# The first two gate/up pairs from rows without the shift, and the second token block's norm behind the seventh pair

## The chip, the cores and the metric

One Trainium2 chip, 8 cores, one program on all of them; each core works on a piece of 1024 tokens and reads all the weights. The time is that of the slowest core, in microseconds of the device. A core has TensorE (PE, matmuls, with PEld for the loading of weights), VectorE (DVE), ScalarE (ACT), GpSimd (POOL, which here mostly issues transfers), SyncE (SP, which issues the others) and 16 DMA engines.

## The reference

A trunk of two layers; each has a SwiGLU feed-forward step, a mixer and a second feed-forward step. Only the head of the first step matters here:

```python
def modulate(h, shift, scale):
    return h * (1 + scale[:, None, :]) + shift[:, None, :]

def swiglu(h, w_gate, w_up, w_down):
    return (jax.nn.silu(h @ w_gate) * (h @ w_up)) @ w_down

mod = (s_cond @ prm['w_ada'][l] + prm['b_ada'][l]).reshape(-1, N_MOD, D_MODEL)
hh = modulate(rms_norm(x, g[0]), mod[:, 0], mod[:, 1])
x = x + 0.5 * mod[:, 2][:, None, :] * swiglu(hh, prm['ffn1_gate'][l], prm['ffn1_up'][l], prm['ffn1_down'][l])
```

D_MODEL is 1024 and the feed-forward width D_FF 2816. `mod` needs a product of the condition with `w_ada`, of which 18 slabs of 512 columns make one layer: slabs 0 and 1 are the shift of the first step, 2 and 3 its scale.

## The kernel before, in words

Everything is held transposed, with the 1024 channels as 8 rows of 128 partitions and the 1024 tokens as two blocks t = 0 and 1 of 512 columns. X holds the tokens in f32, H the normed and modulated rows in bf16, HID the 22 rows of the hidden layer.

The first step's gate and up products (`ffn` of the matmul program, matmuls on L381) go in 44 pairs, each 8 matmuls for a gate and 8 for an up row of 128 hidden channels and one block. `PAIRS` sets the order: pairs 0 to 7 are hidden rows 0 to 7 of block 0, pairs 8 to 15 the same rows of block 1, and then both blocks in turn. ScalarE takes silu of the gate (`silu`), VectorE multiplies it with the up product into HID (`hidden`). The gate banks alternate by the pair's number, and a pair waits for silu and product of the pair two before it.

Weights come as slabs of 1 MB (bf16; read as f32 and cast by the transfer) into a ring of four slots: a modulation slab (wada), or a gate/up slab (wgu), which serves two hidden rows. In this text f0, f1, f2 and f3 are the first gate/up slabs: f0 is for pairs 0 and 1 (and 8 and 9), f1 for 2 and 3, f2 for 4 and 5, f3 for 6 and 7. `LOADS` is the order in which GpSimd issues them; a load waits until the use before it in its slot is over. Before, it is scale, scale, shift, shift, f0, f1, f2, f3, and then four pieces of the down weights WD. SyncE issues X of block 0 at the start, and X of block 1 when f0 has landed.

A modulation slab is multiplied on TensorE by 32 matmuls of one column (`ada`, L391), and VectorE adds its bias into MOD; the scale goes into COEF with the norm's weight.

The norm of a block: ScalarE squares the 8 rows of X (`square`), TensorE sums them by 8 matmuls with a matrix of ones (`ss`, L411), ScalarE makes the reciprocal root by a logarithm and an exponential (`rsqrt`, which needs another function table than silu and square do), VectorE multiplies X by it (`normed`, three buffers), ScalarE applies scale and shift into H (`hmod`). A matmul of a block's first pair waits for each row of H by itself. In block 1, ScalarE squares four rows before and four after silu of pair 4, the sums stand behind pair 4 on TensorE, and the rows of H are made in three parts between the silus of pairs 5, 6 and 7.

ScalarE's operations all have L821 (a helper), VectorE's L1058, L1061 and L1065; they are told apart by what they read and write: SCR<-X is a square, SCR<-pp a silu, SCR<-pp,SM the logarithm, H<-SCR a modulated row, HID<-SCR,pp a product, SCR<-X,SCR a normed row.

Of the kernel before, what the change touches and what calls it, by code (L numbers as in the profile page):

```python
# [7 lines left out]
F32 = mybir.dt.float32  # L8
# [25 lines left out]
for _n in LEAD:  # L34
# [4 lines left out]


ADA_PRO = [(0, 2), (0, 3), (0, 0), (0, 1)]
ADA_GU = {0: {14: (0, 4), 20: (0, 5)},
          1: {10: (0, 16), 15: (0, 17), 20: (1, 2), 25: (1, 3), 30: (1, 0), 35: (1, 1)},
          2: {8: (1, 8), 16: (1, 9), 24: (1, 6), 32: (1, 7), 36: (1, 10)},
# [86 lines left out]
def ada_uses(ls):  # L131
    return [("a",) + x for x in ls]
# [7 lines left out]
            ("a", 0, 14), ("in", "QK1"), ("bt", 2), ("a", 0, 15), ("a", 0, 12), ("a", 0, 13), ("bt", 3), ("out", 0, 0),  # L140
            ("out", 0, 1)]
FOU_LOADS = ada_uses(ADA_FOU) + [("out", 1, 0), ("out", 1, 1)]
LOADS = ada_uses(ADA_PRO) + ffn_uses(0) + MIX_LOADS + ffn_uses(1) + ffn_uses(2) + FOU_LOADS + ffn_uses(3)
DONE = ada_uses(ADA_PRO) + ffn_done(0) + MIX_DONE + ffn_done(1) + ffn_done(2) + FOU_LOADS + ffn_done(3)
DONE_AT = {use: i for i, use in enumerate(DONE)}

# [23 lines left out]
def build():  # L170
# [29 lines left out]
    def sb(name, shape, dt):  # L200
        return es.enter_context(nc.sbuf_tensor(name, list(shape), dt))
# [10 lines left out]
    PAR = sb("PAR", [128, NPAR], F32)  # L212
    SC = sb("SC", [128, 8], BF16)
    SCF = sb("SCF", [128, 8], F32)
    MOD = sb("MOD", [128, 2, 9, 8], F32)
    COEF = sb("COEF", [128, 2, 3, 2, 8], F32)
    SM = sb("SM", [128, 64], F32)
# [5 lines left out]
    def view(flat, off_kib, shape, dt):  # L223
# [4 lines left out]
        if len(shape) > 1:  # L228
# [33 lines left out]
    XC = [view(wdr, 32 + 4 * i, [T], F32) for i in range(2)]  # L262
    T2 = [view(wdr, 40, [T], F32), view(hid, 25, [T], F32), view(hid, 39, [T], F32), view(hid, 35, [T], F32),
          view(wdr, 40, [T], F32), view(hid, 25, [T], F32), XC[0], XC[1]]

    AB = view(hid, 0, [8, 4, 288], BF16)
    ABM = view(hid, 0, [8, 4 * 288], BF16)
# [46 lines left out]
    def wm(jj, j):  # L314
# [14 lines left out]
    s_gm, s_um, s_sg, s_hid, s_dn, s_xup = (sem("gate_mm"), sem("up_mm"), sem("silu"), sem("hid"),  # L329
                                            sem("down_mm"), sem("x_ffn"))  # L330
    s_yo = sem("y_out")

    s_xbm, s_vm, s_gbm, s_bdm, s_qm, s_qss = (sem("xb_mm"), sem("v_mm"), sem("gb_mm"), sem("bd_mm"), sem("qk_mm"),
                                              sem("qk_ss"))
# [16 lines left out]

    ADDED = (2, 3, 6, 7, 8, 9)
    SS_END = list(np.cumsum([0] + [1 if b in ADDED else 8 for b in range(12)]).tolist())

    def given_up(use):

# [14 lines left out]
    def pe_program(e):  # L371
# [41 lines left out]
        def ss_added(b):  # L413
# [4 lines left out]
            q.wait_ge(s_sqa, 7 * ADDED.index(b) + 7)  # L418
            e.matmul(PS[6 + b % 2], ONESB[:], SQS, start=True, stop=True).then_inc(s_ss, 1)

        def ffn(fi):
            l, sub = fi // 2, (fi % 2) * 2
            b1 = NORM[l, sub] + 1
            for p, (f, t) in enumerate(PAIRS[fi]):
                pair = fi * NP + p
                filled(("f", fi, f // 2))
                w = RING[:, SLOT["f", fi, f // 2]]
                cols = slice((f % 2) * 128, (f % 2) * 128 + 128)
                pg = (pair % 2) * 2
                q.wait_ge(s_sg, pair - 1)  # L430
                mm8(PS[pg], w[:, 0:8], cols, t, s_gm, 8 * (b1 - 1 + t))
                if p == 0 and fi in (1, 3):
                    for c in range(6, 8):
                        ss(b1, c)
                q.wait_ge(s_hid, pair - 1)
                mm8(PS[pg + 1], w[:, 8:16], cols, t, s_um)
                if p == 4 and fi == 0:
                    for c in range(8):
                        ss(b1, c)
                if p == 0 and fi == 2:  # L440
                    ss_added(b1)
                if p - 6 in ADA_GU[fi]:
                    q.wait_ge(s_rs, 2 * b1 + 1)
                    ada_sum(*ADA_GU[fi][p - 6])
            q.wait_ge(s_wd, 16 * NG * (fi + 1))
            nb = NORM[(0, 1) if fi == 0 else (1, 0) if fi == 1 else (1, 1)] if fi < 3 else None
            for t in range(2):
                for d in range(8):
                    g = fi * 16 + t * 8 + d
                    q.wait_ge(s_xup, g - 1)  # L450
                    if fi == 1 and g < 18:
                        q.wait_ge(s_ox, 16)
                    for f in range(NF):
                        q.wait_ge(s_hid, fi * NP + POS[fi][f, t] + 1)
                        ins = e.matmul(PS[4 + g % 2], WD[:, f, d * 128:(d + 1) * 128], HID[:, f, tk(t)],  # L455
                                       start=f == 0, stop=f == NF - 1)
                    ins.then_inc(s_dn, 1)
                    if fi < 3:
                        if t == 0 and fi == 0 and d in ADA_DN[fi]:
                            ada(*ADA_DN[fi][d])  # L460
                        if t == 0 and fi > 0 and d - 4 in ADA_DN[fi]:
                            ada_sum(*ADA_DN[fi][d - 4])
                        if d == 0 and t == 1:
                            ss_added(nb)
# [329 lines left out]
        q.wait_ge(s_dsu, DSU_RDY)  # L794
        for c in range(8):
            ss(0, c)
        for ls in ADA_PRO[1:]:
            ada(*ls)
        ffn(0)
        mixer0()  # L800
        ffn(1)
# [10 lines left out]
    def act_program(e):  # L812
# [37 lines left out]
        def silu(pair):  # L850
            q.wait_ge(s_gm, pair + 1)
            q.wait_ge(s_hid, pair - 1)
            act(SG[pair % 2], PS[(pair % 2) * 2], AF.Silu).then_inc(s_sg, 1)

        def ffn(fi):
            l, sub = fi // 2, (fi % 2) * 2
            p0 = fi * NP
            n = 0
            if fi == 0:
                for p in range(4):  # L860
                    silu(p)
                for c in range(4):
                    square(1, c, s_x[1], 16)
                silu(4)
                for c in range(4, 8):
                    square(1, c, s_x[1], 16)
                n = 5
            rsqrt(NORM[l, sub] + 1)
            silu(p0 + n)
            hmod(l, sub, 1, 0, 3)  # L870
            silu(p0 + n + 1)
            hmod(l, sub, 1, 3, 6)
            silu(p0 + n + 2)
            hmod(l, sub, 1, 6, 8)
            for p in range(n + 3, NP):
                silu(p0 + p)
            if fi == 3:
                return
            nl, nsub = ((0, 1), (1, 0), (1, 1))[fi]
            nb = NORM[nl, nsub]  # L880
            for d in range(8):
                square(nb, d, s_xup, fi * 16 + d + 1)
            square(nb + 1, 0, s_xup, fi * 16 + 9)
            rsqrt(nb)
            q.wait_ge(s_um, (fi + 1) * NP)
            for d in range(1, 8):
                square(nb + 1, d, s_xup, fi * 16 + 9 + d)
                if d in (1, 2):
                    hmod(nl, nsub, 0, 4 * (d - 1), 4 * d)
# [151 lines left out]
        for c in range(8):  # L1041
            square(0, c, s_x[0], 16)
        rsqrt(0)
        hmod(0, 0, 0, 0, 8)
        ffn(0)
        mixer0()
        ffn(1)
# [6 lines left out]
    def dve_program(e):  # L1054
# [90 lines left out]
        def hidden(fi, p):  # L1145
            pair = fi * NP + p
            f, t = PAIRS[fi][p]
            q.wait_ge(s_sg, pair + 1)
            q.wait_ge(s_um, pair + 1)
            tt_(HID[:, f, tk(t)], SG[pair % 2], PS[(pair % 2) * 2 + 1], ALU.mult).then_inc(s_hid, 1)  # L1150

        def ffn(fi):
# [4 lines left out]
                q.wait_ge(s_ao, NI)  # L1157
            if fi == 3:
                q.wait_ge(s_fm, 26)
            n = 5 if fi == 0 else 0  # L1160
            for p in range(n):
                hidden(fi, p)
            normed(b1, 0, 3)
            hidden(fi, n)
            normed(b1, 3, 6)
            hidden(fi, n + 1)
            normed(b1, 6, 8)
            for p in range(n + 2, NP):
                hidden(fi, p)
                for p0, ls in ADA_GU[fi].items():  # L1170
                    if p0 <= p < p0 + 4:
                        ada_add(*ls, 2 * (p - p0), 2 * (p - p0) + 2)
                    if p == p0 + 4:
                        ada_parts(*ls)
                    if p == p0 + 6:
                        ada(*ls)
# [307 lines left out]
        setup()  # L1484
        ada(*ADA_PRO[0])
        ada(*ADA_PRO[1])
        normed(0, 0, 3)
        ada(*ADA_PRO[2])
        ada(*ADA_PRO[3])
        normed(0, 3, 8)  # L1490
        ffn(0)
        mixer0()
        ffn(1)
# [6 lines left out]
    def pool_program(e):  # L1500
# [27 lines left out]

        def ffn(fi):
            for use in ffn_uses(fi):  # L1530
                load(use)
                if fi == 0 and use[0] == "f" and 3 <= use[2] < 8:
                    for i in ((0, 1, 2, 3), (4, 5), (6, 7), (8, 9), (10,))[use[2] - 3]:
                        load_down(fi, i)
                    if use[2] == 7:
                        e.dma_start(out=BD[:], in_=bd_d).then_inc(s_bd, 16)
                if fi > 0 and use[0] == "f" and 1 <= use[2] < 10:
                    for i in ((0,), (1,), (2,), (3,), (4,), (5,), (6,), (7, 8), (9, 10))[use[2] - 1]:
                        load_down(fi, i)

        for use in ada_uses(ADA_PRO):
            load(use)
        ffn(0)
        def v_bf16(tt):
# [72 lines left out]
    def sp_program(e):  # L1617
# [1 line left out]
        e.dma_start(out=PAR[:], in_=par_d).then_inc(s_par, 16)  # L1619
        e.dma_start(out=X[:, 0], in_=xin[0]).then_inc(s_x[0], 16)  # L1620
        e.dma_start(out=SB2[:], in_=sb2_d).then_inc(s_sb2, 16)
        q.wait_ge(s_ring[SLOT["f", 0, 0]], FULL["f", 0, 0])
        e.dma_start(out=X[:, 1], in_=xin[1]).then_inc(s_x[1], 16)
        def keys_out(u):
            q.wait_ge(s_qw, 2 * u + 2)
# [227 lines left out]
```

## Time and profile before

| | us |
|---|---|
| median of 2 timed runs (1309.68 and 1351.39) | 1330.54 |
| profiled execution | 1307.9 |
| its span, first to last instruction, slowest core (core 3) | 1306.4 |
| spans of the 8 cores | 1296.6 to 1306.4 |
| busy: TensorE, VectorE, ScalarE | 1207.0, 557.7, 418.2 |

The rows below are of the profiled execution, and all of core 3 unless they name another core. A time is counted from the start of the span.

### The profile page before, as it was taken

How to read it: one execution, taken by the hardware profiler on the slowest of the kernel's cores; microseconds unless marked ns; L12 is line 12 of the kernel's file. 1: busy time of each engine (PE TensorE's matmuls, PEld its weight loads, DVE VectorE, ACT ScalarE, POOL GpSimd, SP SyncE). 2: the span in 40 equal slices, each digit the busy share in tenths (PEclk: the TensorE clock that was granted, in tenths of full speed). 3: DMA queues.
4: the chain of work that ended last, by engine and by line, in shares of the span. 5: the costliest groups of instructions: out<-in, count | busy, mean ns of one | idle time of the engine just before them, and what ended most of it. 6: DMA issues, size and time to landing. Idle time of an engine off the chain costs nothing.

```text
span 1306.4 us, 17481 instructions; the slowest of 8 cores (1296.6 to 1306.4 us)
## 1 busy us (share of the span) xinstructions
PE 1207.0 (92%) x6414; PEld 560.9 (43%) x6414; DVE 557.7 (43%) x840; ACT 418.2 (32%) x598; POOL 118.6 (9%) x170
## 2 busy tenths in 40 slices
PE   1599999999796689999899999999997999999999
PEld 1244444444342344444344444444444444444444
DVE  1133412345985665355536434445634354422111
ACT  3351111237775875411111341111134253111100
POOL 1001000012351010001100001000000000010000
PEclk8799999999897889999999999999997999999999
DMA  9969966414425278589981069897316335893011
GB/s 185 203 108 163 172 114 114 77 17 99 106 48 93 53 126 146 93 139 153 172 157 26 1 103 159 156 170 142 67 27 175 54 69 93 159 146 64 17 57 57
DMA packets 27938, 139.75 MB, mean 107 GB/s; under 512 B 5072, under 2 KB 5328, under 8 KB 15952
## 3 DMA queue, kind: packets, MB, share of 16 engines
q0 software_dynamic: 22096, 121.12, 54.1%
q1 hardware_dynamic: 5760, 17.52, 3.8%
q8 instruction: 53, 0.87, 0.3%
q14 instruction: 29, 0.24, 0.1%
HBM read 251.33 MB, written 8.40 MB: 199 GB/s over the span
## 4 chain that ended last, share of the span: by engine, by line
PE 82%; DMA 7%; ACT 4%; DVE 3%; issue 3%; POOL 0%; DVEq 0%; ACTq 0%; POOLq 0%
PE pp L381 44%; PE pp L455 23%; DMA RING<-wgu 5%; PE pp L484 4%; DMA RING<-wada 2%; PE pp L758 2%; ACT SCR L821 2%; PE pp L645 1%; PE pp L622 1%; PE pp L554 1%; PE pp L533 1%; PE pp L508 1%; ACT H L821 1%; PE pp L391 1%; PE pp L628 1%
## 5 line engine op out<-in xcount | busy, mean ns | idle before, releaser
L381 PE MATMUL pp<-H,RING 128*128 128x512 bf16 x2880 | 633.4, 382 | 16.3 <-DMA RING<-wgu 14.5
L381 PEld LDWEIGHTS pp<-H,RING 128*128 128x128 bf16 x2880 | 282.0, 98 | 358.8 <-issue 28.9
L821 ACT ACTIVATE SCR<-pp 128x512 f32<-128x512 f32 (+1 forms) x226 | 150.6, 668 | 515.2 <-PE pp L381 468.2
L455 PE MATMUL pp<-HID,WD 128*128 128x512 bf16 x1408 | 306.3, 379 | 0.0
L1058 DVE TENSOR_TENSOR HID<-SCR,pp 128x512 bf16<-128x512 f32 x176 | 121.0, 688 | 359.9 <-PE pp L381 354.5
L455 PEld LDWEIGHTS pp<-HID,WD 128*128 128x128 bf16 x1408 | 137.2, 98 | 164.2
L1061 DVE SCALAR_TENSOR_TENSOR X<-pp,COEF,X 128x512 f32<-128x512 f32 x96 | 71.9, 751 | 215.6 <-PE pp L455 191.5
L821 ACT ACTIVATE SCR<-X 128x512 bf16<-128x512 f32 (+1 forms) x96 | 58.8, 625 | 219.1 <-DVE X L1061 187.2
L1061 DVE SCALAR_TENSOR_TENSOR SCR<-RING,SCF,SCR 128x512 f32<-128x512 bf16 x133 | 99.6, 749 | 8.7 <-DVE SCR L1061 0.5
L821 ACT ACTIVATE H<-SCR,MOD,COEF 128x512 bf16<-128x512 f32 x96 | 71.7, 805 | 20.5 <-DVE MOD L1058 14.0
L1058 DVE TENSOR_TENSOR SCR<-X,SCR 128x512 f32<-128x512 f32 x96 | 62.2, 687 | 20.9 <-ACT SCR L821 19.3
L1517 POOL DMA_DIRECT2D RING<-wgu x44 | 23.5, 534 | 387.3 <-PE pp L381 253.0
L391 PE MATMUL pp<-SC,RING 128*128 128x1 bf16 x544 | 16.4, 164 | 35.1 <-DMA RING<-wada 31.5
L1517 POOL DMA_DIRECT2D RING<-wada x36 | 20.0, 556 | 311.9 <-PE pp L381 229.1
L622 PE MATMUL pp<-RING,SB 128*128 128x256 bf16 (+1 forms) x160 | 25.1, 290 | 23.5 <-DVE HID L1343 12.2
L1058 DVE TENSOR_TENSOR SCR<-SCR 128x512 f32<-128x512 f32 (+1 forms) x61 | 41.9, 686 | 4.8 <-ACT SCR L821 2.5
L484 PE MATMUL pp<-H,RING 128*128 128x512 bf16 x160 | 39.4, 379 | 0.0
L645 PE MATMUL pp<-SCR,HID 128*128 128x256 bf16 (+1 forms) x224 | 34.2, 282 | 0.3 <-DVE HID L1058 0.3
L1527 POOL DMA_DIRECT2D WD<-wdn x44 | 23.5, 538 | 114.9 <-PE pp L455 76.1
L821 ACT ACT_TABLE_LOAD x22 | 28.2, 1283 | 15.7 <-PE pp L411 4.6
L391 PEld LDWEIGHTS pp<-SC,RING 128*128 128x128 bf16 x544 | 16.1, 99 | 38.1 <-issue 36.5
L554 PE MATMUL pp<-H,RING 128*128 128x512 bf16 x128 | 32.2, 391 | 0.1
(108 smaller groups left out, 649.3 us busy)
## 6 DMA issues: line engine op xcount, KB each, us to landing
RING<-wgu POOLq DMA_DIRECT2D x44, 1024.0 KB, 13.5
RING<-wada POOLq DMA_DIRECT2D x36, 1024.0 KB, 10.9
WD<-wdn POOLq DMA_DIRECT2D x44, 512.0 KB, 16.3
RING<-win POOLq DMA_DIRECT2D x5, 1024.0 KB, 9.1
X<-xin SPq DMA_DIRECT2D x2, 2048.0 KB, 15.7
RING<-wout POOLq DMA_DIRECT2D x4, 1024.0 KB, 9.7
yout<-X SPq DMA_DIRECT2D x16, 256.0 KB, 2.0
RING<-btab POOLq DMA_DIRECT2D x4, 896.0 KB, 8.9
```

The costliest lines, as they stand in the source:

```text
L381: ins = e.matmul(out, wv[:, k, cols], H[:, k, tk(t)], start=k == 0, stop=k == 7)
L391: ins = e.matmul(PS[ADA_PS.get((l, s), 7)][:, cc:cc + 1], w[:, k, cc * 128:(cc + 1) * 128], SC[:, k:k + 1], start=k == 0, stop=k == 7)
L455: ins = e.matmul(PS[4 + g % 2], WD[:, f, d * 128:(d + 1) * 128], HID[:, f, tk(t)], start=f == 0, stop=f == NF - 1)
L484: ins = e.matmul(PS[OUT_PS[o]], w[:, k, (d % 4) * 128:(d % 4) * 128 + 128], mixed_rows(l, k, t), start=k == 0, stop=k == 7)
L554: ins = e.matmul(PS[QK_PP[u] * 2 + half], w[:, k, c0:c0 + 128], H[:, k, tk(t)], start=k == 0, stop=k == 7)
L622: e.matmul(S[:, h, a, cols], SB2[:, own, :], tb[:, h, var, e0 + cols.start:e0 + cols.stop], start=a == 0 and i == 0, stop=False)
L645: ins = e.matmul(PS[4 + ci % 2][:, h * 256 + cols.start:h * 256 + cols.stop], Vz[:, jt, j, h * 64:h * 64 + 128], EB[n % 3][:, h, a, cols], ...
L758: ins = e.matmul(PP[i % 2][:, tk(part)], AB[:, tt, g, part * 128:(part + 1) * 128], tab[:, tt, tk(tb)], start=tt == 0, stop=tt == 7)
L821: return e.activation(out=out, in_=in_, func=func, **kw)
L1058: return e.tensor_tensor(out=out, in0=in0, in1=in1, op=op)
L1061: return e.scalar_tensor_tensor(out=out, in0=in0, scalar=scalar, in1=in1, op0=op0, op1=op1)
L1517: e.dma_start(out=dst, in_=src).then_inc(s_ring[s], 16)
```

## The change

f0 is loaded third, ahead of the shift's two slabs. Pairs 0 and 1 are multiplied from rows that have the scale but not the shift: VectorE keeps the normed rows in XN (f32, in HID's space), ScalarE writes them scaled into H (`s_hp`). When the shift's slabs have been multiplied, 32 matmuls of one column (`shift_rows`) multiply the shift by the gate and up weights of these two pairs, and the four columns, BIA, go into the silu as its bias and into the product as an added scalar. VectorE writes the shifted rows of block 0 into H by 8 tensor_scalar operations, and the other pairs use those. Pair 0 uses banks 4 and 5, so that pair 2 doesn't wait for it.

In block 1 the squares stand behind the silus of pairs 4 and 5, the sums behind pair 6, and the rows of H in two parts, three ahead of the silu of pair 7 and five behind it. SyncE issues X of block 1 when f1 has landed, no longer f0.

```diff
-LOADS = ada_uses(ADA_PRO) + ffn_uses(0) + MIX_LOADS + ffn_uses(1) + ffn_uses(2) + FOU_LOADS + ffn_uses(3)
+LOADS = ada_uses(ADA_PRO[:2]) + ffn_uses(0)[:1] + ada_uses(ADA_PRO[2:]) + ffn_uses(0)[1:] + MIX_LOADS + ffn_uses(1) + ffn_uses(2) + FOU_LOADS + ffn_uses(3)
...
+        def shift_rows():
+
+            q.wait_ge(s_shb, 1)
+            q.wait_ge(s_rs, 1)
+            w = RING[:, SLOT["f", 0, 0]]
+            for i in range(2 * EARLY):
+                for k in range(8):
+                    ins = e.matmul(PS[6][:, i:i + 1], w[:, (i % 2) * 8 + k, (i // 2) * 128:(i // 2) * 128 + 128],
+                                   SHB[:, k:k + 1], start=k == 0, stop=k == 7)
+            ins.then_inc(s_bim, 1)
...
+                if pair < EARLY:
+                    for part, done in ((0, s_gm), (1, s_um)):
+                        for k in range(8):
+                            q.wait_ge(s_hp, k + 1)
+                            ins = e.matmul(PS[pg + part], w[:, part * 8 + k, cols], H[:, k, tk(0)], start=k == 0, stop=k == 7)
+                        ins.then_inc(done, 1)
+                    if pair == EARLY - 1:
+                        for ls in ADA_PRO[2:]:
+                            ada(*ls)
+                        shift_rows()
+                    continue
...
-                if p == 4 and fi == 0:
+                if p == 6 and fi == 0:
                     for c in range(8):
                         ss(b1, c)
...
             if fi == 0:
-                for p in range(4):
+                for p in range(5):
                     silu(p)
                 for c in range(4):
                     square(1, c, s_x[1], 16)
-                silu(4)
+                silu(5)
                 for c in range(4, 8):
                     square(1, c, s_x[1], 16)
-                n = 5
...
+                silu(6)
+                rsqrt(1)
+                hmod(0, 0, 1, 0, 3)
+                silu(7)
+                hmod(0, 0, 1, 3, 8)
+                n = 8
...
-        hmod(0, 0, 0, 0, 8)
+        q.wait_ge(s_coef, COEF_N[0, 0, "scale"])
+        for c in range(8):
+            q.wait_ge(s_tm, c + 1)
+            act(H[:, c, tk(0)], XN[:, c, :], AF.Identity, scale=scale_of(0, 0, c)).then_inc(s_hp, 1)
...
+            if pair < EARLY:
+                stt(HID[:, f, tk(t)], PS[pair_bank(pair) + 1], BIA[:, 2 * pair + 1:2 * pair + 2], SG[pair % 2], ALU.add,
+                    ALU.mult).then_inc(s_hid, 1)
+                return
...
+            if fi == 0:
+                for p in range(7):
+                    hidden(fi, p)
+                normed(b1, 0, 3)
+                hidden(fi, 7)
+                normed(b1, 3, 8)
...
+        q.wait_ge(s_adad, ADA_N[0, 1] + 1)
+        e.tensor_copy(out=SHB[:], in_=MOD[:, 0, 0, :]).then_inc(s_shb, 1)
+        q.wait_ge(s_um, EARLY)
+        q.wait_ge(s_tm, 8)
+        for c in range(8):
+            ts(H[:, c, tk(0)], XN[:, c, :], scale_of(0, 0, c), shift_of(0, 0, c), ALU.mult, ALU.add).then_inc(s_h, 1)
+        q.wait_ge(s_bim, 1)
+        e.tensor_copy(out=BIA[:], in_=PS[6][:, 0:2 * EARLY]).then_inc(s_bia, 1)
...
-        q.wait_ge(s_ring[SLOT["f", 0, 0]], FULL["f", 0, 0])
+        q.wait_ge(s_ring[SLOT["f", 0, 1]], FULL["f", 0, 1])
         e.dma_start(out=X[:, 1], in_=xin[1]).then_inc(s_x[1], 16)
```

TensorE's program at its head, before; SC is the condition, H the rows, pp a bank of sums, ONESB the ones:

```order
L391 MATMUL pp<-SC,RING 128x1 x32
L411 MATMUL pp<-SCR,ONESB 128x512 x8
L391 MATMUL pp<-SC,RING 128x1 x96
L381 MATMUL pp<-H,RING 128x512 x80
L411 MATMUL pp<-SCR,ONESB 128x512 x8
L381 MATMUL pp<-H,RING 128x512 x256
```

The same stretch in the change, where SHB is the shift in bf16:

```order
L402 MATMUL pp<-SC,RING 128x1 x32
L422 MATMUL pp<-SCR,ONESB 128x512 x8
L402 MATMUL pp<-SC,RING 128x1 x32
L456 MATMUL pp<-H,RING 128x512 x32
L402 MATMUL pp<-SC,RING 128x1 x64
L439 MATMUL pp<-SHB,RING 128x1 x32
L392 MATMUL pp<-H,RING 128x512 x80
L422 MATMUL pp<-SCR,ONESB 128x512 x8
L392 MATMUL pp<-H,RING 128x512 x224
```

The 32 matmuls of pairs 0 and 1 moved ahead of the shift's 64 one-column matmuls, 32 more follow those, and the second block's sums moved from behind pair 4 to behind pair 6.

ScalarE's program from the silus of the first pairs to those behind pair 7, before:

```order
L821 ACTIVATE SCR<-pp 128x512 x4
L821 ACTIVATE SCR<-X 128x512 x4
L821 ACTIVATE SCR<-pp 128x512
L821 ACTIVATE SCR<-X 128x512 x4
L821 ACTIVATE SCR<-pp,SM 128x512
L821 ACTIVATE SCR<-SCR 128x512
L821 ACTIVATE SCR<-pp 128x512
L821 ACTIVATE H<-SCR,MOD,COEF 128x512 x3
L821 ACTIVATE SCR<-pp 128x512
L821 ACTIVATE H<-SCR,MOD,COEF 128x512 x3
L821 ACTIVATE SCR<-pp 128x512
L821 ACTIVATE H<-SCR,MOD,COEF 128x512 x2
```

And in the change:

```order
L855 ACTIVATE SCR<-pp,BIA 128x512 x2
L855 ACTIVATE SCR<-pp 128x512 x3
L855 ACTIVATE SCR<-X 128x512 x4
L855 ACTIVATE SCR<-pp 128x512
L855 ACTIVATE SCR<-X 128x512 x4
L855 ACTIVATE SCR<-pp 128x512
L855 ACTIVATE SCR<-pp,SM 128x512
L855 ACTIVATE SCR<-SCR 128x512
L855 ACTIVATE H<-SCR,MOD,COEF 128x512 x3
L855 ACTIVATE SCR<-pp 128x512
L855 ACTIVATE H<-SCR,MOD,COEF 128x512 x5
```

The silus of pairs 5 and 6 moved ahead of the root, so that only the silu of pair 7 stands between the rows of H.

## Rows read from the trace of the kernel before

**Rows 1.** The cores: span and mean granted clock of TensorE.

```profile
core 3: 1306.4 us, clock 0.970
```

**Rows 2.** The page's part 4: the chain that ended last, by engine.

```profile
PE 82%; DMA 7%; ACT 4%; DVE 3%; issue 3%; POOL 0%; DVEq 0%; ACTq 0%; POOLq 0%
```

**Rows 3.** That chain in order of time, 0 to 80 us: start, length, what.

```profile
2.73 27.74 DMA RING<-wada
...
32.26 30.13 DMA RING<-wgu
```

**Rows 4.** TensorE's timeline, 0 to 160 us: start, length, what [idle before, releaser].

```profile
18.06 0.99 PE L391 MATMUL pp<-SC,RING 128*128 128x1 bf16 x32 [18.06 <-DMA RING<-wada]
...
30.73 0.99 PE L391 MATMUL pp<-SC,RING 128*128 128x1 bf16 x32 [5.12 <-DMA RING<-wada]
37.85 0.99 PE L391 MATMUL pp<-SC,RING 128*128 128x1 bf16 x32 [6.13 <-DMA RING<-wada]
43.43 15.29 PE L381 MATMUL pp<-H,RING 128*128 128x512 bf16 x64 [4.59 <-DMA RING<-wgu]
62.63 5.30 PE L381 MATMUL pp<-H,RING 128*128 128x512 bf16 x16 [3.91 <-DMA RING<-wgu]
67.77 1.89 PE L411 MATMUL pp<-SCR,ONESB 128*128 128x512 bf16 x8
69.50 55.42 PE L381 MATMUL pp<-H,RING 128*128 128x512 bf16 x256
```

**Rows 5.** Windows: busy time by engine; last granted clock, DMA share, GB/s written.

```profile
43.20:62.40 19.20, 15.29 (x64) 6.56 (x64) 3.24 (x5) 6.19 (x10) 0.00 (x0) 0.92 1.01 223
...
62.60:66.40 3.80, 3.77 (x11) 1.45 (x12) 0.00 (x0) 1.83 (x5) 0.00 (x0) 0.58 0.98 168
```

**Rows 6.** Issues of f3 and X (timeline), and each one's time to landing.

```profile
39.38 0.53 POOL L1517 DMA_DIRECT2D RING<-wgu  x1 [6.59 <-PE pp L391]
RING<-wgu POOLq DMA_DIRECT2D x1, 1024.0 KB, 28.9
43.26 0.33 SPq L1623 DMA_DIRECT2D X<-xin  x1
X<-xin SPq DMA_DIRECT2D x1, 2048.0 KB, 18.0
```

**Rows 7.** ScalarE's timeline, 61 to 81 us.

```profile
61.69 2.19 ACT L821 ACTIVATE SCR<-X 128x512 bf16<-128x512 f32 x4 [3.94 <-DMA X<-xin]
...
66.34 2.17 ACT L821 ACTIVATE SCR<-X 128x512 bf16<-128x512 f32 x4
69.74 1.28 ACT L821 ACT_TABLE_LOAD   x1 [1.23 <-PE pp L411]
...
72.46 1.28 ACT L821 ACT_TABLE_LOAD   x1
73.76 0.60 ACT L821 ACTIVATE SCR<-pp 128x512 f32<-128x512 f32 x1
74.25 2.21 ACT L821 ACTIVATE H<-SCR,MOD,COEF 128x512 bf16<-128x512 f32 x3
...
79.44 1.51 ACT L821 ACTIVATE H<-SCR,MOD,COEF 128x512 bf16<-128x512 f32 x2
```

**Rows 8.** VectorE's timeline, 72 to 75 us.

```profile
72.62 1.90 DVE L1058 TENSOR_TENSOR SCR<-X,SCR 128x512 f32<-128x512 f32 x3 [3.89 <-ACT SCR L821]
74.53 0.69 DVE L1058 TENSOR_TENSOR HID<-SCR,pp 128x512 bf16<-128x512 f32 x1
```

**Rows 9.** Groups by shape, VectorE, whole span: busy us, mean ns | idle before.

```profile
L1065 DVE TENSOR_SCALAR SCR<-RING,SCF 128x512 f32<-128x512 bf16 x19 | 9.1, 481 | 5.8 <-DMA RING<-wada 5.7
L1066 DVE TENSOR_SCALAR WD<-HID,PAR 128x1024 f32<-128x1024 f32 x1 | 2.1, 2097 | 0.0
```

**Rows 10.** TensorE's timeline of cores 0 and 5 at the same stall.

```profile
62.64 3.61 PE L381 MATMUL pp<-H,RING 128*128 128x512 bf16 x16 [3.26 <-DMA RING<-wgu]
63.29 5.30 PE L381 MATMUL pp<-H,RING 128*128 128x512 bf16 x16 [2.25 <-DMA RING<-wgu]
```

More of the change, by code:

```diff
@@ L41 @@
 ADA_PRO = [(0, 2), (0, 3), (0, 0), (0, 1)]
+EARLY = 2
 ADA_GU = {0: {14: (0, 4), 20: (0, 5)},
@@ L214, in build @@
     SCF = sb("SCF", [128, 8], F32)
+    SHB = sb("SHB", [128, 8], BF16)
+    BIA = sb("BIA", [128, 2 * EARLY], F32)
     MOD = sb("MOD", [128, 2, 9, 8], F32)
@@ L264, in build @@
           view(wdr, 40, [T], F32), view(hid, 25, [T], F32), XC[0], XC[1]]
+    XN = view(hid, 28, [8, 512], F32)
     AB = view(hid, 0, [8, 4, 288], BF16)
@@ L331, in build @@
     s_yo = sem("y_out")
+    s_hp, s_shb, s_bim, s_bia = sem("h_unshifted"), sem("shift_bf16"), sem("bias_mm"), sem("bias")
     s_xbm, s_vm, s_gbm, s_bdm, s_qm, s_qss = (sem("xb_mm"), sem("v_mm"), sem("gb_mm"), sem("bd_mm"), sem("qk_mm"),
@@ L353, in build, with pair_bank @@
     SS_END = list(np.cumsum([0] + [1 if b in ADDED else 8 for b in range(12)]).tolist())
+    def pair_bank(pair):
+        return 4 if pair == 0 else (pair % 2) * 2
     def given_up(use):
@@ L428, in ffn @@
                 cols = slice((f % 2) * 128, (f % 2) * 128 + 128)
-                pg = (pair % 2) * 2
-                q.wait_ge(s_sg, pair - 1)
+                pg = pair_bank(pair)
+                if pair < EARLY:
[9 more added lines that the diff above has]
+                    continue
+                if pair > EARLY:
+                    q.wait_ge(s_sg, pair - 1)
                 mm8(PS[pg], w[:, 0:8], cols, t, s_gm, 8 * (b1 - 1 + t))
@@ L434, in ffn @@
                         ss(b1, c)
-                q.wait_ge(s_hid, pair - 1)
+                if pair > EARLY:
+                    q.wait_ge(s_hid, pair - 1)
                 mm8(PS[pg + 1], w[:, 8:16], cols, t, s_um)
-                if p == 4 and fi == 0:
+                if p == 6 and fi == 0:
                     for c in range(8):
@@ L796, in pe_program @@
             ss(0, c)
-        for ls in ADA_PRO[1:]:
-            ada(*ls)
+        ada(*ADA_PRO[1])
         ffn(0)
@@ L852, in silu @@
             q.wait_ge(s_hid, pair - 1)
+            if pair < EARLY:
+                q.wait_ge(s_bia, 1)
+                act(SG[pair % 2], PS[pair_bank(pair)], AF.Silu, bias=BIA[:, 2 * pair:2 * pair + 1]).then_inc(s_sg, 1)
+                return
             act(SG[pair % 2], PS[(pair % 2) * 2], AF.Silu).then_inc(s_sg, 1)
@@ L857, in ffn @@
             p0 = fi * NP
-            n = 0
             if fi == 0:
-                for p in range(4):
+                for p in range(5):
                     silu(p)
@@ L863, in ffn @@
                     square(1, c, s_x[1], 16)
-                silu(4)
+                silu(5)
                 for c in range(4, 8):
                     square(1, c, s_x[1], 16)
-                n = 5
[L868 to L875, printed above, removed]
+                silu(6)
[4 more added lines that the diff above has]
+                n = 8
+            else:
+                rsqrt(NORM[l, sub] + 1)
+                silu(p0)
+                hmod(l, sub, 1, 0, 3)
+                silu(p0 + 1)
+                hmod(l, sub, 1, 3, 6)
+                silu(p0 + 2)
+                hmod(l, sub, 1, 6, 8)
+                n = 3
+            for p in range(n, NP):
                 silu(p0 + p)
@@ L1149, in hidden @@
             q.wait_ge(s_um, pair + 1)
+            if pair < EARLY:
+                stt(HID[:, f, tk(t)], PS[pair_bank(pair) + 1], BIA[:, 2 * pair + 1:2 * pair + 2], SG[pair % 2], ALU.add,
+                    ALU.mult).then_inc(s_hid, 1)
+                return
             tt_(HID[:, f, tk(t)], SG[pair % 2], PS[(pair % 2) * 2 + 1], ALU.mult).then_inc(s_hid, 1)
@@ L1159, in ffn @@
                 q.wait_ge(s_fm, 26)
[L1160 to L1168, printed above, removed]
+            if fi == 0:
[4 more added lines that the diff above has]
+                normed(b1, 3, 8)
+            else:
+                normed(b1, 0, 3)
+                hidden(fi, 0)
+                normed(b1, 3, 6)
+                hidden(fi, 1)
+                normed(b1, 6, 8)
+            for p in range(8 if fi == 0 else 2, NP):
                 hidden(fi, p)
@@ L1486, in dve_program @@
         ada(*ADA_PRO[1])
-        normed(0, 0, 3)
+        q.wait_ge(s_rs, 2)
+        for c in range(8):
+            tt_(XN[:, c, :], X[:, 0, c, :], RS[0], ALU.mult).then_inc(s_tm, 1)
         ada(*ADA_PRO[2])
         ada(*ADA_PRO[3])
-        normed(0, 3, 8)
+        q.wait_ge(s_adad, ADA_N[0, 1] + 1)
+        e.tensor_copy(out=SHB[:], in_=MOD[:, 0, 0, :]).then_inc(s_shb, 1)
+        q.wait_ge(s_um, EARLY)
+        q.wait_ge(s_tm, 8)
+        for c in range(8):
+            ts(H[:, c, tk(0)], XN[:, c, :], scale_of(0, 0, c), shift_of(0, 0, c), ALU.mult, ALU.add).then_inc(s_h, 1)
+        q.wait_ge(s_bim, 1)
+        e.tensor_copy(out=BIA[:], in_=PS[6][:, 0:2 * EARLY]).then_inc(s_bia, 1)
+        q.wait_ge(s_bia, 1)
         ffn(0)
@@ L1530, in ffn @@
             for use in ffn_uses(fi):
-                load(use)
+                if fi > 0 or use != ("f", 0, 0):
+                    load(use)
                 if fi == 0 and use[0] == "f" and 3 <= use[2] < 8:
@@ L1539, in ffn @@
                         load_down(fi, i)
-        for use in ada_uses(ADA_PRO):
+        for use in ada_uses(ADA_PRO[:2]) + [("f", 0, 0)] + ada_uses(ADA_PRO[2:]):
             load(use)
```

## The prediction

> **What bounds the kernel now.** I read the cores first: the profiled execution is that of the slowest core, span 1306.4 us at a granted clock of 0.970 [rows 1]. Then the chain that ended last: TensorE holds 82% of it, DMA 7% [rows 2]. So the work between is a row of matmuls, and what TensorE waits for at its head is the only thing that this change, which touches the first 90 us, can move. The chain of the first 80 us shows whose time that head is: 27.74 us of modulation slabs, then 30.13 us of gate/up slabs [rows 3]. From the start to 62.6 us the chain is DMA, with nearly nothing of TensorE on it.
>
> The timeline of TensorE says how the slabs come. The first modulation slab releases it at 18.06 us, the first gate/up slab (f0, for pairs 0 and 1) at 43.43: four gaps, (43.43 - 18.06) / 4 = 6.34 us a slab. The 64 matmuls of pairs 0 to 3 follow, then a wait of 3.91 us until 62.63 for slab f2 (pairs 4 and 5). Pair 4 ends, the 8 sums of the second token block take 67.77 to 69.50, and from 69.50 on 256 matmuls take 55.42 us, 3.46 us a pair, with no wait [rows 4]. Pair 8, the first of the second token block, so ends at 69.50 + 4 x 3.46 = 83.36. **This is the point I carry to the end**: behind it the work hangs together (slabs are requested as pairs finish), so what pair 8 loses or gains, the span does.
>
> The 16 DMA engines are full meanwhile: a share of 1.01 from 43.2 to 62.4 us and 0.98 behind it [rows 5]. A slab that is asked for earlier pushes another one back.
>
> **The change, part by part.**
>
> *f0 is asked for third instead of fifth.* By 6.34 us a slab it lands where the third slab did, at 30.73 [rows 4], and pairs 0 and 1 can run then: 32 matmuls, 6.9 us at full clock, and about 1.4 us more after the idle time, since 64 of them took 15.29 us at 43.43 where 64 x 0.2165 makes 13.86. They end near 39.1. Nothing is won yet: the shift's two slabs move back by one place, the last to 43.4. TensorE sits idle from 40.1 (after the first of them, 0.99 us for 32 one-column matmuls [rows 4]) to 43.4, then multiplies it and the bias, 32 more, until about 46; it then waits for f1.
>
> *f1 to f3.* All the bytes that stood ahead of f1 stand there still. f0 landed at 43.24 (the second block's input was issued at its landing, 43.26 [rows 6]); the slab in its place is now the shift's last, and f1 lands a slab later, 43.24 + 6.34 = 49.6. Only then is the input X of the second block issued: 6.3 us later than before. It takes 18.0 us beside slabs [rows 6], so it lands at 67.6. Before, f1, f2 and X shared the engines from 43.24 to 62.39 (19.15 us); now f2, f3 and X do, equal bytes, so f3 lands at 49.6 + 19.15 = 68.75. Before it landed at 39.38 + 28.9 = 68.3 [rows 6]: **the early pairs buy f3 nothing.** Pairs 2 and 3 run from 49.8, 6.9 us and 1.4 for the clock, to 58.1; f2 lands between 49.6 + 6.34 = 55.9 and one slab before f3, 62.4, so pairs 4 and 5 end between 65.0 and 69.3. I take the middle, and TensorE then waits for f3 until 69.0 (0.24 us from landing to start, as at 62.63).
>
> *The bias.* Eight extra products on VectorE go into the gap before f1, with the copies and the 32 one-column matmuls. A shifted row by tensor_scalar is bounded by 0.48 us (bf16 in) and 2.10 / 2 = 1.05 us (f32, twice the columns) [rows 9], nearest the second by type: 3.8 to 8.4 us from 44.9 on. At 1.05 the last row comes at 53.3, where the slow-clock matmul that wants it stands at 52.8: under 1 us, and f3 covers it. Cover gone, it would cost up to 2 us. Silu of pairs 0 and 1 then waits for the bias; only pair 3 stands behind that.
>
> *Squares and sums behind pair 6.* Here the price is. X lands at 67.6, its first square follows 0.43 us later (61.69 against 43.26 + 18.0); two groups of four squares (2.19 and 2.17 us) with a silu (0.60) between end at 73.0 [rows 7]. TensorE runs pair 6 from 69.0 to 72.45 and then the sums, 1.73 us: 74.18. That is 4.7 us later than before (69.50), though pair 6 itself starts 3.9 us earlier (before: 69.50 + 3.46 = 72.96). From there, by the durations of before [rows 7, 8]:
> - the table load starts 0.24 us later (69.74 against 69.50), load, logarithm and exponential take 2.72 (to the next load at 72.46): 77.14
> - the first product on VectorE: 0.17 us of wait and 0.69: 77.99
> - three rows of H on ScalarE, 2.21 us: 80.2
> - now the silu of pair 7, with its table load: 72.46 to 74.36 before, 1.90 us: 82.1
> - VectorE's product for pair 7, queued ahead of the five normed rows: 0.17 + 0.69, then the fourth normed row 0.69: 83.65
> - five rows of H at 0.74 us: 87.3
>
> TensorE has finished pair 7 at 74.18 + 3.46 = 77.64. It takes three rows of H, stands from 80.4 to 84.4, takes the other five as they come, and ends pair 8's gate at 87.5, its up product 1.73 us later: 89.3. Before, the rows came at 74.25 to 80.95, between three silus, under pairs 6 and 7 [rows 7], and nothing waited. The loss is 89.3 - 83.36 = **5.9 us**.
>
> To this comes the clock. After the stall at 62.63 pair 4 took 5.30 us instead of 3.46 on this core, +1.84 [rows 4]: the granted clock of that stretch is 0.58 of 2.4 GHz, most of it at 1.2 [rows 5]. The stall of 4 us inside pair 8 costs between nothing (five of its matmuls are paced by H) and 8 x 0.21 = 1.7 us for the up product; I take 0.7. In all **+6.6 us**.
>
> *Two rules weighed against the rows.* The silu's table load used to lie under pairs and now lies on the path; its row shows 1.28 us, with the silu 1.30 us behind its start [rows 7]. The Trainium skill (ScalarE: Activation LUTs, What ACT_TABLE_LOAD costs) gives about 2.66 us for every switch of sets, its drain with it; by that the two switches on this path would cost 2 x 1.38 = 2.8 us more, an estimate from that page, and the time would be 1317.3 us. The rows are of these very two switches and show no such drain, so it has no chance of its own.
>
> The other is the clock after a wait, and it is a rival (second, below): of eight cores three lost 1.7 us at the stall of 62.6 us and five did not; two rows show one of each [rows 10]. The Trainium skill (TensorE: Matmul & The Clock Gate, HAM oscillation) has the burst behind a DMA wait start at low clock every time. By that rule pair 6 pays too, as in that rival; by the rows it does on three cores of eight.
>
> **The time.** The profiled execution took 1307.9 us for a span of 1306.4; the two timed runs lie at 1309.68 and 1351.39, and their median, 1330.54, lies 22.6 above the profiled one. I forecast an execution like the profiled one and the run beside it: 1307.9 + 6.6 = 1314.5 us.
>
> **Rivals.**
> - *First, not slower: the early pairs pay.* Pair 8 could start at 77.6 instead of 79.9 if H were there: 1307.9 - 2.2 = 1305.7. For this X and f3 must both land some 6 us earlier, so f2, f3 and X in 13 us instead of 19.15, at 223 x 19.15 / 13 = 328 GB/s, where rows show 223 at best beside X [rows 5]. Nor does another share between the queues help: were X first, f3 would end last at 68.75, and the sums stand behind pair 6; were the slabs first, X would, and the squares with it. Break-even is 5.9 us of the 19.15.
> - *Second, more: the clock at both places.* Pair 6 starts after a wait of up to 4 us and pays 1.84; everything behind, the sums included, moves by it; pair 8's up product pays its 1.7. 5.9 + 1.84 + 1.7 = 9.4: 1317.3.
> - *Third, the change doesn't do what it says: pairs 0 and 1 don't come early*, because rows of H or f0 come late. For the path it is nearly nothing: 3.3 us of slack before the shift's last slab, 3.8 before f1, some more before f3. Then 1314.5 to 1316.
> - *Fourth: part of the loss comes back later*, where TensorE now waits for slabs and need not. Rows speak against it, since those slabs are issued when earlier pairs release their buffers, and so shift along; all of 3 us back would make 1311.5.
>
> **How the numbers follow.** Forecast 0.60, second rival 0.22, third 0.05, fourth 0.08, first 0.05. The unknowns inside the forecast: f1's slab gap (5.6 to 7.1 us in the single gaps), up to 1 us; the clock, -0.7 to +1; the difference of 1.8 us between the profiled execution and the run beside it. With the second and fourth rival, and the upper part of the first, the range is 1307 to 1321. Over 2% (26 us, about what a measurement of this kernel tells from no change) nothing here gives: the first pairs come at most 12.7 us earlier (43.43 - 30.73), and the dearest rival costs 9.4. Faster 0.01, within 2% 0.97, slower 0.02.
>
> **What would show it.** Right: pairs 0 and 1 near 31 to 39 us; f1's matmuls near 50; X issued there and landing at 67 to 68; pair 6 near 69; the sums near 74; in pair 8 a wait of TensorE for ScalarE's H between the third and fourth matmul, 4 us; the 35 pairs behind it unchanged. Wrong: pair 6 well before 68, or pair 8 without that wait, makes the first rival; the same pattern with pair 6 at 5.3 us makes the second.

## The result, and the profile after

| | before | after |
|---|---|---|
| median of all timed runs, us | 1309.79 (10 runs) | 1318.1 (11 runs) |
| profiled execution, us | 1307.9 | 1316.3 |
| span of its slowest core, us | 1306.4 | 1314.7 |

The ratio is 1.0065, with a 95% interval of 1.0049 to 1.0081: a loss of 8.5 us (6.4 to 10.6). Some executions of every kernel here took longer, with a lower mean granted clock on some of their cores (the run of 1351.39 us that was known at the forecast is taken for one of them by its time), and they are left out of the ratios, except for one experiment, where some cores had that clock in every execution.

The cores first: the slowest is core 1 now (span, mean granted clock), against [rows 1].

```profile
core 1: 1314.7 us, clock 0.967
```

The page's part 4, the chain by engine, against [rows 2]. TensorE lost two points of the span to DMA, ScalarE and VectorE.

```profile
PE 80%; DMA 8%; ACT 5%; DVE 4%; issue 3%; POOL 0%; DVEq 0%; ACTq 0%; POOLq 0%
```

The chain in order of time, 0 to 100 us (start, length, what), against [rows 3]. f3 is asked for at 45.00 and sets pair 6; the row that released TensorE at 62.6 us before was f2's.

```profile
20.00 23.23 DMA RING<-wada
...
45.00 23.39 DMA RING<-wgu
...
79.97 1.28 ACT L855
81.27 0.61 ACT SCR L855
```

TensorE's timeline, against [rows 4]. Pairs 0 and 1 run from 31.03, the shift's last slab and the bias at 43.47 and 45.26, pairs 2 to 5 from 49.93, pair 6 from 68.63, the sums at 72.08, pair 7 from 73.81. Then pair 8 takes single matmuls as rows of H come, and stands 3.91 us ahead of the fourth.

```profile
31.03 9.93 PE L456 MATMUL pp<-H,RING 128*128 128x512 bf16 x32 [5.29 <-ACT H L855]
...
43.47 0.98 PE L402 MATMUL pp<-SC,RING 128*128 128x1 bf16 x32 [1.73 <-DMA RING<-wada]
45.26 0.99 PE L439 MATMUL pp<-SHB,RING 128*128 128x1 bf16 x32 [0.80 <-DVE SHB L1548]
49.93 15.93 PE L392 MATMUL pp<-H,RING 128*128 128x512 bf16 x64 [3.69 <-DMA RING<-wgu]
68.63 3.61 PE L392 MATMUL pp<-H,RING 128*128 128x512 bf16 x16 [2.77 <-DMA RING<-wgu]
72.08 1.89 PE L422 MATMUL pp<-SCR,ONESB 128*128 128x512 bf16 x8
73.81 3.62 PE L392 MATMUL pp<-H,RING 128*128 128x512 bf16 x16
...
80.10 0.38 PE L392 MATMUL pp<-H,RING 128*128 128x512 bf16 x1 [0.33 <-ACT H L855]
84.38 48.47 PE L392 MATMUL pp<-H,RING 128*128 128x512 bf16 x205 [3.91 <-ACT H L855]
```

ScalarE's timeline, against [rows 7]: squares from 67.33, the root from 74.05, three rows of H from 77.72, the table load and silu of pair 7, and five rows from 83.42. Before, the second load and a silu stood ahead of the first row and two silus between the rows, all of it under pairs 5 to 7 and the start of pair 8. The last row is the silu of pair 9, which I use below as a mark.

```profile
67.33 2.19 ACT L855 ACTIVATE SCR<-X 128x512 bf16<-128x512 f32 x4 [5.60 <-DMA X<-xin]
...
69.91 2.18 ACT L855 ACTIVATE SCR<-X 128x512 bf16<-128x512 f32 x4
...
74.05 1.28 ACT L855 ACT_TABLE_LOAD   x1 [1.49 <-PE pp L422]
...
77.72 2.23 ACT L855 ACTIVATE H<-SCR,MOD,COEF 128x512 bf16<-128x512 f32 x3 [0.96 <-DVE SCR L1105]
...
83.42 3.65 ACT L855 ACTIVATE H<-SCR,MOD,COEF 128x512 bf16<-128x512 f32 x5 [1.56 <-DVE SCR L1105]
...
93.28 0.60 ACT L855 ACTIVATE SCR<-pp 128x512 f32<-128x512 f32 x1 [4.74 <-PE pp L392]
```

Issue of X (timeline) and its time to landing, against [rows 6]: 6.5 us later than before, landing at 67.3.

```profile
49.77 0.33 SPq L1689 DMA_DIRECT2D X<-xin  x1
X<-xin SPq DMA_DIRECT2D x1, 2048.0 KB, 17.5
```

VectorE's timeline, against [rows 8]: the eight shifted rows of block 0, and the product of pair 7 ahead of the last five normed rows.

```profile
45.00 3.92 DVE L1113 TENSOR_SCALAR H<-HID,COEF,MOD 128x512 bf16<-128x512 f32 x8
...
82.03 0.69 DVE L1105 TENSOR_TENSOR HID<-SCR,pp 128x512 bf16<-128x512 f32 x1 [3.20 <-ACT SCR L855]
82.64 3.10 DVE L1105 TENSOR_TENSOR SCR<-X,SCR 128x512 f32<-128x512 f32 x5
```

Windows behind the hole (granted clock third from the end), against [rows 5]: 0.50, that is 1.2 GHz, for 7 us, with DMA idle.

```profile
84.30:88.00 3.70, 3.13 (x6) 0.77 (x7) 1.44 (x3) 2.82 (x5) 0.00 (x0) 0.50 0.00 0
88.00:91.50 3.50, 3.50 (x10) 1.29 (x9) 0.18 (x1) 0.55 (x1) 0.00 (x0) 0.50 0.00 0
91.50:95.00 3.50, 3.50 (x18) 1.61 (x17) 0.54 (x2) 0.60 (x1) 0.00 (x0) 1.00 0.02 5
```

One core tells little, since cores differ by several us at the start. So I took the start of pair 9's silu on each of the 8 cores and its mean, called the mark below: 84.5 us before, 94.1 after, 9.6 later. The 8 spans have means of 1301.9 and 1312.1: what is lost by pair 9 is there at the end.

### The profile page after: what moved, and what is told of

Its sections match the earlier page's. It is cut to its first block, busy times and chain, and to the rows that moved or that the text cites. A ratio compares the mean times of both kernels' runs of the same rounds, so it can differ in the third digit from the quotient of the medians.

```text
span 1314.7 us, 17562 instructions; the slowest of 8 cores (1307.0 to 1314.7 us)
## 1 busy us (share of the span) xinstructions
PE 1215.2 (92%) x6446; PEld 562.9 (43%) x6446; DVE 562.0 (43%) x850; ACT 418.4 (32%) x598; POOL 118.7 (9%) x170
## 4 chain that ended last, share of the span: by engine, by line
PE 80%; DMA 8%; ACT 5%; DVE 4%; issue 3%; POOL 0%; DVEq 0%; ACTq 0%; POOLq 0%
PE pp L392 43%; PE pp L490 23%; DMA RING<-wgu 5%; PE pp L519 4%; DMA RING<-wada 3%; PE pp L793 2%; ACT SCR L855 2%; PE pp L680 1%; PE pp L657 1%; ACT L855 1%; PE pp L589 1%; PE pp L402 1%; ACT H L855 1%; PE pp L568 1%; PE pp L543 1%
## 5 line engine op out<-in xcount | busy, mean ns | idle before, releaser
L855 ACT ACTIVATE SCR<-pp 128x512 f32<-128x512 f32 (+2 forms) x224 | 149.6, 669 | 515.9 <-PE pp L392 468.9
L855 ACT ACTIVATE H<-SCR,MOD,COEF 128x512 bf16<-128x512 f32 x88 | 66.0, 807 | 8.9 <-DVE SCR L1105 8.8
L1105 DVE TENSOR_TENSOR SCR<-X,SCR 128x512 f32<-128x512 f32 x88 | 56.8, 686 | 18.7 <-ACT SCR L855 18.6
L657 PEld LDWEIGHTS pp<-RING,SB 128*128 128x128 bf16 x160 | 14.6, 106 | 33.9 <-issue 29.8
## 6 DMA issues: line engine op xcount, KB each, us to landing
RING<-wada POOLq DMA_DIRECT2D x36, 1024.0 KB, 11.8
WD<-wdn POOLq DMA_DIRECT2D x44, 512.0 KB, 17.5
```

The source lines that it names most:

```text
L657: e.matmul(S[:, h, a, cols], SB2[:, own, :], tb[:, h, var, e0 + cols.start:e0 + cols.stop], start=a == 0 and i == 0, stop=False)
L855: return e.activation(out=out, in_=in_, func=func, **kw)
L1105: return e.tensor_tensor(out=out, in0=in0, in1=in1, op=op)
```

## The experiments

The theory: the place of the second block's norm costs all of it. Rivals: X comes late, because it is issued at f1's landing; or the early pairs and their bias cost it. The rows of a run are of its slowest core, and the mark is the mean of its 8 cores.

**The place alone.** The kernel before with the sums behind pair 6 and the silus and rows in the change's order (ScalarE and VectorE as in the change's `fi == 0` branch):

```diff
-                if p == 4 and fi == 0:
+                if p == 6 and fi == 0:
```

> The kernel before with one part of the change alone: the second block's squares, sums and rows of H stand where the change puts them (sums behind pair 6, silu of pair 7 between the third and fourth row). X is issued at f0's landing as before, and no pair comes early. Theory (the place costs it: the norm starts when pair 6 is over, and pair 8 has no cover left for its rows): 6 to 10 us slower than before, with the same wait of about 4 us inside pair 8. Rival 1 (X comes late because it is issued at f1's landing): within 1.5 us of before, since X is on time here. Rival 2 (the early pairs and their bias cost it): within 1.5 us of before.

Measured: 1.0082 (1.0066 to 1.0098), 10.7 us slower; the mark 10.0 us later. Its TensorE's timeline: X is on time and pairs 4 to 6 run through, yet the sums end no earlier than in the change, and the hole of 3.90 us is there.

```profile
63.32 10.52 PE L381 MATMUL pp<-H,RING 128*128 128x512 bf16 x47 [2.74 <-DMA RING<-wgu]
73.68 1.89 PE L411 MATMUL pp<-SCR,ONESB 128*128 128x512 bf16 x8
...
81.68 0.38 PE L381 MATMUL pp<-H,RING 128*128 128x512 bf16 x1 [0.33 <-ACT H L821]
85.95 5.96 PE L381 MATMUL pp<-H,RING 128*128 128x512 bf16 x11 [3.90 <-ACT H L821]
```

Both rivals fall: this kernel has neither a late X nor early pairs, and loses as much.

**The early pairs alone.** The change with the norm in the place of before and X issued at the time of before:

```diff
-                if p == 6 and fi == 0:
+                if p == 4 and fi == 0:
...
-        q.wait_ge(s_ring[SLOT["f", 0, 1]], FULL["f", 0, 1])
+        q.wait_ge(s_ring[SLOT["a", 0, 1]], FULL["a", 0, 1])
```

> The change without its second part: pairs 0 and 1 come early from unshifted rows, with the bias, but the second block's norm stands where it stood before, and X is issued when the shift's last slab has landed, which is the moment of before (about 43 us). Theory (bytes ahead of f2 and f3 are the same, so nothing is won at pair 4): within 2 us of before, TensorE idle some 4 us more ahead of f2. Rival 2 (early pairs and bias cost it): 6 to 9 us slower. The hope behind the early pairs (their 7 us come off the path): 5 to 7 us faster.

Measured: 0.9998 (0.9988 to 1.0008); the mark 0.2 us later. Its TensorE's timeline has f1's pairs at 54.64, after 7.14 us of waiting, pair 4 at 63.94, pair 5 at 69.11, near where before has them (62.63 and 69.50 in [rows 4]); on the mean of the cores the sums end 0.2 us later. The idle time expected ahead of f2 stands ahead of f1.

```profile
54.64 8.99 PE L392 MATMUL pp<-H,RING 128*128 128x512 bf16 x31 [7.14 <-DMA RING<-wgu]
63.94 3.61 PE L392 MATMUL pp<-H,RING 128*128 128x512 bf16 x16 [0.30 <-DMA RING<-wgu]
...
69.11 31.24 PE L392 MATMUL pp<-H,RING 128*128 128x512 bf16 x142
```

So the early pairs neither win nor lose: the time comes back as a longer wait for f1 (7.14 us), since the bytes ahead of f1, f2 and f3 did not become fewer. f3 landed at 68.8 us on the mean of the cores before, at 69.3 after and at 69.4 here (issue plus time to landing).

**X sooner.** The second line of that diff alone:

```diff
-        q.wait_ge(s_ring[SLOT["f", 0, 1]], FULL["f", 0, 1])
+        q.wait_ge(s_ring[SLOT["a", 0, 1]], FULL["a", 0, 1])
```

> The change with X issued 6 us sooner, at the landing of the shift's last slab, all else as in the change. X should land near 61 us instead of 67, f2 near 62. Theory (the sums stand behind pair 6, which waits for f3, and f3's landing is fixed by the bytes): within 2 us of the change, 7 to 10 us slower than before. Rival 1 (X's lateness): within 2 us of before.

Measured: 1.0065 (1.0049 to 1.008), the change's own ratio; the mark 9.8 us later. TensorE's timeline: pairs 4 to 6 in a row from 63.15, sums at 73.51, the hole.

```profile
63.15 10.52 PE L392 MATMUL pp<-H,RING 128*128 128x512 bf16 x47 [0.82 <-DMA RING<-wgu]
73.51 1.89 PE L422 MATMUL pp<-SCR,ONESB 128*128 128x512 bf16 x8
...
85.78 14.48 PE L392 MATMUL pp<-H,RING 128*128 128x512 bf16 x49 [3.73 <-ACT H L855]
```

**The place put back, X late.** The first line of the early pairs' diff alone (with ScalarE and VectorE):

```diff
-                if p == 6 and fi == 0:
+                if p == 4 and fi == 0:
```

> The change with the second block's norm in the place of before (sums behind pair 4, rows of H between the silus of pairs 5, 6 and 7), X still issued at f1's landing. Now pair 5 stands behind sums that wait for X at 67 us. Theory: pair 4 ends near 62, sums end near 73, pairs 5 to 8 run without a hole: pair 8 ends 3 to 5 us later than before, 4 us sooner than in the change. Rival 1 (X's lateness is all of it): as slow as the change, 8 us. Rival 2: as slow as the change.

Measured: 1.0052 (1.0036 to 1.0068), 6.8 us slower; the mark 6.4 us later, more than the 3 to 5 expected and 3.2 sooner than in the change. TensorE's timeline shows why: the sums come in two halves at 70.23 and 72.79, each waiting for squares, at 1.2 GHz (four in 2.15 us), and pair 5 starts at 74.73. I had counted the wait for X and not that clock. With X late, the old place is no way out; it needs X on time.

```profile
70.23 2.15 PE L422 MATMUL pp<-SCR,ONESB 128*128 128x512 bf16 x4 [6.51 <-ACT SCR L855]
72.79 2.15 PE L422 MATMUL pp<-SCR,ONESB 128*128 128x512 bf16 x4 [0.41 <-ACT SCR L855]
74.73 25.55 PE L392 MATMUL pp<-H,RING 128*128 128x512 bf16 x116
```

**The rows ahead of the silu.** The change with the silu of pair 7 behind all rows of H (and `normed(b1, 0, 8)` ahead of `hidden(fi, 7)`):

```diff
-                hmod(0, 0, 1, 0, 3)
-                silu(7)
-                hmod(0, 0, 1, 3, 8)
+                hmod(0, 0, 1, 0, 8)
+                silu(7)
```

> The change with the silu of pair 7 (and VectorE's product behind it) moved from between the third and fourth row of the second block's H to behind the eighth. Theory, by the change's own rows: the eighth row is then written at about 84 us instead of 87, the hole of 4 us inside pair 8 goes, and with it most of the low clock behind it (1.4 us on the mean of the cores), so 4 to 6 us of the 8.5 come back and 3 to 4.5 us stay, which is the lateness of the sums alone. If the lateness of the sums were the whole price: within 1.5 us of the change.

Measured: 1.0043 (1.0028 to 1.0058), 5.6 us slower than before; the mark 6.3 us later, 3.3 better than the change, less than the 4 to 6 expected. Its ScalarE's timeline has the eight rows in one piece, and the window behind shows part of what did not come back: TensorE, fed one row in 0.72 us, stays at 0.50 (1.2 GHz). From the silu of pair 8 to that of pair 9 it takes 4.10 us on the mean of the cores, against 4.88 in the change and 3.45 before.

```profile
81.12 5.77 ACT L855 ACTIVATE H<-SCR,MOD,COEF 128x512 bf16<-128x512 f32 x8 [0.96 <-DVE SCR L1104]
86.91 1.28 ACT L855 ACT_TABLE_LOAD   x1
84.20:88.00 3.80, 3.30 (x7) 0.90 (x8) 1.35 (x2) 3.78 (x5) 0.00 (x0) 0.50 0.00 0
```

So the price of the place has two parts: 3.3 us for the silu, its load and VectorE's product between the rows, and 6.3 us for sums that end when only pair 7 is left as cover, the low clock among them. The expectation had 3 to 4.5 us for the second part, from the sums of core 1 against those of core 3 before; on the mean of the cores the sums of this kernel end 6.6 us later than before (75.4 for 68.8).

**X in two halves, with and without the early pairs.** Two attempts to let f2 land sooner: the early pairs with the norm in its old place, and the kernel before, each with

```diff
+        for h, use in ((0, ("f", 0, 0)), (1, ("f", 0, 1))):
+            q.wait_ge(s_ring[SLOT[use]], FULL[use])
+            e.dma_start(out=X[:, 1, 4 * h:4 * h + 4], in_=xin[1][:, 4 * h:4 * h + 4]).then_inc((s_x[1], s_xh)[h], 16)
```

and the eight squares together ahead of the silu of pair 4 (with the early pairs the first half waits for the shift's last slab).

> The early pairs with the norm in its old place, and X of the second block issued in two halves, at the landings of the shift's last slab and of f1; the eight squares stand together ahead of the silu of pair 4. By the bytes, f2 should land near 60 us instead of 63.3 and f3 near 69 as ever. Theory (f2's landing sets pairs 4 and 5, f3's the rest): the sums fit into what was a wait for f3, pair 8 starts near 76 instead of 78.5, 2 to 3.5 us faster than before. If f2 lands no sooner: within 1 us of before.

> The kernel before with X in the same two halves (at the landings of f0 and f1) and the eight squares together, without early pairs or bias. Theory: pairs 0 to 3 end near 59 us, before f2, and so as fast as the kernel with the early pairs and the halves, within 1 us of it, 2 to 3.5 us faster than before. If the early pairs are what makes room: no faster than before.

Measured: with the early pairs 1.0236 (1.0217 to 1.0254). In each of its executions between two and all eight cores had a low mean clock (0.953 and less); in the profiled one all did, at 0.81 from about 80 to 240 us (first row below). So this ratio tells of that clock and not of the halves, and why the clock fell each time stays open. What the halves do shows ahead of 80 us: on the mean of the cores f2 landed at 60.8 us (62.6 before), but the sums ended at 71.2, 2.4 us later than before. And the cores that kept a mean clock above 0.96, 26 spans in its six executions, took 1307.6 us on the mean, against 1303.8 for such cores of the kernel before, run beside it. So the 2 to 3.5 us expected were not won, and some 3.7 lost.

Without the early pairs 1.0023 (1.001 to 1.0035), 3.0 us slower, the mark 3.8 us later: neither 2 to 3.5 us faster nor as fast as before. Here too f2 came sooner (60.8 us on the mean; TensorE starts pair 4 at 62.22 after 0.44 us of waiting), but the second half of X landed 16.5 us after its issue, nearly what the whole X takes, and the sums waited for it until 72.07. The rows: a window of the first kernel and its second half's landing, then the second kernel's landing and TensorE's timeline.

```profile
80.00:240.00 160.00, 160.00 (x626) 66.69 (x624) 40.48 (x63) 25.04 (x42) 11.09 (x21) 0.81 0.63 107
X<-xin SPq DMA_DIRECT2D x1, 1024.0 KB, 17.3
```

```profile
X<-xin SPq DMA_DIRECT2D x1, 1024.0 KB, 16.5
62.22 3.61 PE L381 MATMUL pp<-H,RING 128*128 128x512 bf16 x16 [0.44 <-DMA RING<-wgu]
...
70.14 2.14 PE L411 MATMUL pp<-SCR,ONESB 128*128 128x512 bf16 x4 [3.44 <-ACT SCR L821]
72.07 56.48 PE L381 MATMUL pp<-H,RING 128*128 128x512 bf16 x251
```

No version tried here beats the kernel before.

## Why the prediction was right or wrong, point by point

- **The early pairs buy nothing**: right, and shown by the early pairs alone (0.9998). f1's matmuls at 49.93 for 49.8 forecast, pair 6 at 68.63 for 69.0.
- **X at 67.6**: right (67.3). But X's lateness costs nothing in this place: with X sooner the mark is 9.8 us later instead of 9.6, since the sums stand behind pair 6 and pair 6 behind f3.
- **The sums and what follows**: right step by step on core 1. End of the sums 73.81 for 74.18, first three rows over at 79.95 for 80.2, silu of pair 7 over at 81.87 for 82.1, last row at 87.07 for 87.3, a hole of 3.91 us for 4. That the place alone costs all of it is shown by the kernel that has only the place (1.0082). That core 1 fits so closely is in part luck: its sums end earliest of the eight, whose mean is 75.10.
- **The bias**: the mechanism was right, the choice between its bounds wrong: a shifted row took 0.49 us (3.92 / 8), the lower bound, not 1.05. At 0.49 the eight are over at 48.92, under the wait for f1; at 1.05 they would have ended at 53.4, 3.5 us after f1's first matmul.
- **The table load**: 1.28 us, with the silu 1.30 behind its start, as the rows said.
- **The clock behind the hole: a term that was mis-sized.** I took 0.7 us between 0 and 1.7. Pair 8's up product began at 1.2 GHz on all cores: from the silu of pair 8 to that of pair 9 it was 4.88 us on the mean of 8 cores, instead of 3.46, so 1.4, and 1.9 on the slowest (87.95 to 93.28). I had argued that matmuls paced by rows cost nothing at low clock, and took less than half of my upper bound for the up product behind them; the clock was still low there on every core.
- **The lateness of the sums: the other term that was mis-sized.** I took 4.7 us, from core 3, which had paid 1.84 us for the clock at pair 4, so that its sums ended at 69.50; five cores had not paid it, and the mean of the eight was 68.66. After, the mean is 75.10 for 74.18 forecast. So the sums end 6.4 us later on the mean of the cores, where core 1 against core 3 shows 4.3. The mark moved by 8 to 11.8 us on the single cores (11.8 on core 0, 10.8 on core 4), against 7.9 between the slowest of each kernel.
- **The second rival** (pair 6 at low clock) happened on two cores of eight, 0 and 3 (5.30 us for 16 matmuls), not on the slowest.
- **The time: a base that hid the direction.** The forecast, 1314.5 us, is the profiled execution plus 6.6. It stood 16 us under the median of 1330.54 that two runs gave for before, while the text sums a loss: set against that median, it points to a gain. With ten runs the median of before is 1309.79 and that of after 1318.1, so the kernel is slower, as the sum said and the time beside the median did not.

So the forecast of +6.6 us stands against +8.4 in the profiled executions and 8.5 (6.4 to 10.6) in the timed ones. The mechanism held; two terms of the sum were too small. Between the slowest cores the mark moved 1.3 us more than forecast, of which the clock is 1.2. On the mean of the cores it moved 3.0 us more: 1.8 for the lateness of the sums, 0.7 for the clock, and some 0.5 that no single term holds.

## What to carry to other kernels

Work moved ahead of a wait for DMA wins nothing where the bytes ahead of the next need stay the same: count what lands before each slab is wanted, not when the engine could start. A norm's chain of short steps over three engines needs cover of its own length, so placing its first step later is paid nearly one to one once the cover is gone (sums 6.6 us later, mark 6.3 us later, with the rows ahead of the silu). Where TensorE is fed row by row, price the first matmuls behind the rows at 1.2 GHz too: 1.4 us here. And where cores differ, sum a loss on their mean, not on one of them.

## What was not expected of the hardware

X in halves took longer than X in one piece. The second half landed 16.5 to 17.3 us after its issue, against 17.5 to 18.0 for all of X, but it had stood behind the first half on the same queue. The packets say what each took: in the kernel with halves alone the first half's run from 48.80 to 58.78 us and the second's from there to 68.42, although it was issued at 52.76. The rows give X's queue in these two stretches: packets, MB, share of the 16 engines.

```profile
q1 hardware_dynamic: 144, 1.07, 36.0%
q1 hardware_dynamic: 144, 1.03, 34.3%
```

From the first packet to the last, on the mean of the cores, that is 19.3 us for 2 MB in halves against 12.7 before and 12.9 after. The whole X goes in packets of 16 KB that take 0.79 us each, a half in packets of 8 KB that take 0.42; the slabs' packets beside them take 0.76. The Trainium skill (DMA: Bandwidth & Descriptors, Queues, rings and completion order) says that each DMA engine takes turns between queues packet by packet. The rows agree with that: with one packet of X and one of a slab in turn, the 8 packets of an engine make 8 x (0.79 + 0.76) = 12.4 us and the 16 packets of the halves 16 x (0.42 + 0.76) = 18.9, two estimates from these durations. No run here changed the size of the packets alone.
